# A hybrid decoder block on eight cores: software pipelines of the mixer made deeper, weights laid out in contiguous runs, and x tiles 4 to 15 loaded without a wait for the first weights

**Profiler page.** One profiled execution on the slowest core, in us unless ns is written; L12 is line 12 of the kernel. 1 busy time (PEld: TensorE's weight loads), 2 busy tenths in 40 slices (PEclk: granted clock), 3 DMA queues, 4 the chain that ended last, 5 costly groups with the idle time before them and its releaser, 6 DMA issues.

```text
span 2735.7 us, 40744 instructions; the slowest of 8 cores (2720.3 to 2735.7 us)
## 1 busy us (share of the span) xinstructions
PE 2464.0 (90%) x12686; PEld 1203.5 (44%) x12896; DVE 1557.3 (57%) x2436; ACT 806.0 (29%) x1628; POOL 555.7 (20%) x650
## 2 busy tenths in 40 slices
PE   3887889867778878999999999999999999999998
PEld 2434567723333333444444444444444444444443
DVE  4665786456676657777777702004778877720003
ACT  4533433455554542222222200002222222210002
POOL 0134665533332310111011011100101011011112
PEclk9988999999999998999999999999999999999999
DMA  9566947534566576866766696666999976775557
GB/s 254 131 102 109 113 77 104 129 112 119 145 169 170 155 188 101 139 87 83 93 87 84 93 176 108 106 104 111 162 169 172 182 92 84 93 116 77 77 77 254
DMA packets 479824, 342.29 MB, mean 125 GB/s; under 512 B 182016, under 2 KB 442496, under 8 KB 470656
## 3 DMA queue, kind: packets, MB, share of 16 engines
q0 software_dynamic: 260944, 173.10, 46.2%
q1 hardware_dynamic: 218672, 166.57, 23.0%
HBM read 406.65 MB, written 63.96 MB: 172 GB/s over the span
## 4 chain that ended last, share of the span: by engine, by line
PE 74%; DVE 8%; issue 6%; DMA 5%; ACT 4%; SPq 1%; POOL 1%; DVEq 0%; ACTq 0%; POOLq 0%
PE ps L650 37%; PE ps L676 22%; PE ps L617 3%; PE ps L441 2%; PE ps L452 2%; PE ps L554 2%; PE ps L463 2%; DMA ws.6_48<-w_in 1%; ACT hn.144_186 L1525 1%; PE ps L588 1%; DVE ast.26_68 L1018 1%; DMA raw.150_192<-w_up 1%; DVE ast.27_69 L1018 1%; DVE xr.140_182 L1069 1%; DVE xr.139_181 L1069 1%
## 5 line engine op out<-in xcount | busy, mean ns | idle before, releaser
L1177 DVE TENSOR_TENSOR hf.236_278<-ps,gpo.191_233 128x512 f32<-128x512 f32 x16 | 11.1, 691 | 252.0 <-ACT junk.146_188 L1574 238.3
L650 PE MATMUL ps<-hnT.145_187,wsm.155_197 128*128 128x512 bf16 x517 | 120.2, 379 | 0.6
L650 PE MATMUL ps<-hnT.145_187,wsm.154_196 128*128 128x512 bf16 x517 | 120.2, 379 | 0.6
L650 PE MATMUL ps<-hnT.145_187,wsm.153_195 128*128 128x512 bf16 x517 | 120.2, 379 | 0.6
L650 PE MATMUL ps<-hnT.145_187,wsm.152_194 128*128 128x512 bf16 x518 | 120.1, 379 | 0.5
L1115 DVE TENSOR_TENSOR wsm.155_197<-raw.151_193 128x1024 bf16<-128x1024 bf16 x110 | 74.7, 682 | 53.2 <-PE ps L676 47.6
L1574 ACT ACTIVATE ps<-ps 128x512 f32<-128x512 f32 x32 | 18.6, 582 | 291.9 <-DVE ev.177_219 L1170 140.6
L1574 ACT ACTIVATE junk.146_188<-ps 128x512 bf16<-128x512 f32 x16 | 9.6, 597 | 257.1 <-PE ps L676 257.1
L1809 POOL DMA_DIRECT2D raw.148_190<-w_gate x22 | 25.3, 1149 | 278.8 <-PE ps L650 210.7
L1115 DVE TENSOR_TENSOR wsm.152_194<-raw.148_190 128x1024 bf16<-128x1024 bf16 x110 | 74.7, 682 | 10.3 <-DMA raw.148_190<-w_gate 10.1
L1115 DVE TENSOR_TENSOR wsm.154_196<-raw.150_192 128x1024 bf16<-128x1024 bf16 x110 | 75.0, 682 | 7.6 <-DMA raw.150_192<-w_up 7.6
(11 more groups left out here) (1449 smaller groups left out, 6240.6 us busy)
## 6 DMA issues: line engine op xcount, KB each, us to landing
raw.148_190<-w_gate POOLq DMA_DIRECT2D x22, 1024.0 KB, 9.2
raw.149_191<-w_up POOLq DMA_DIRECT2D x22, 1024.0 KB, 9.2
raw.151_193<-w_gate POOLq DMA_DIRECT2D x22, 1024.0 KB, 11.8
raw.150_192<-w_up POOLq DMA_DIRECT2D x22, 1024.0 KB, 11.2
woscr<-w_o POOLq DMA_DIRECT2D x16, 512.0 KB, 9.9
xr.139_181<-x SPq DMA_DIRECT2D x8, 1024.0 KB, 5.9
xr.140_182<-x SPq DMA_DIRECT2D x8, 1024.0 KB, 6.5
hscr<-xr.139_181 SPq DMA_DIRECT2D x8, 1024.0 KB, 4.0
```

Of the source, the lines that this page charges most:

```text
L650: mi = mm(ps[:, (2 + p) % 8, :], lhsT=lhs[:, c, :], rhs=rhs[:, c, :], start=(c == 0), stop=(c == 7))
```

**Old kernel.**

| what | before |
|---|---|
| time, median of three | 2869.6 us |
| time of the profiled execution | 2737.35 us |
| its span, slowest of 8 cores (2720.3 to 2735.7) | 2735.7 us |
| TensorE busy | 2464.0 us (90%) |
| VectorE busy | 1557.3 us (57%) |
| ScalarE busy | 806.0 us (29%) |
| GpSimd busy | 555.7 us (20%) |
| mean granted TensorE clock, this core | 0.965 |
| chain that ended last | TensorE 74%, VectorE 8%, issue 6%, DMA 5%, ScalarE 4% |

**Task.**

```python
D_MODEL = 2048; SEQ = 2048; HEAD_DIM = 64; N_Q_HEADS = 16; N_KV_HEADS = 4; WINDOW = 128
D_SSM = 1024; SSM_GROUP = 16; N_SSM_GROUPS = 64; SSM_STATE = 64; D_IN = 2560; D_FF = 5632

xn = rms_norm(x, g_pre_mix)
q, k, v, u = split(xn @ w_in)                    # 1024 | 256 | 256 | 1024 columns
q, k = rotary(q, positions), rotary(k, positions)
attn = sliding_window_attention(q, k, v, sinks)  # window 128, blocks of 128 queries against 256 keys
# S5: per group of 16 channels, 64 complex states, s[t] = lambda * s[t-1] + Bbar u[t]
y = real(C s) + d_skip * u
z = gelu(y)
ssm = z * sigmoid(z @ w_glu + b_glu)
mixed = concat([rms_norm(attn, g_attn_out), rms_norm(ssm, g_ssm_out)])
h = x + rms_norm(mixed @ w_o, g_post_mix)
hn = rms_norm(h, g_pre_ffn)
ff = (silu(hn @ w_gate) * (hn @ w_up)) @ w_down
out = h + rms_norm(ff, g_post_ffn)
```

**Change tried.**

1. The weights `w_in`, `w_glu`, `w_gate`, `w_up` and `w_down` are laid out on the host so that one load reads one contiguous run per partition (16 KB for a `w_gate` slab in place of 16 runs of 1 KB). The u channels are permuted on the host as well, so that the u and z round trips read and write one 4 KB run per partition in one DMA in place of eight DMAs.
2. The state-space steps run one deeper: `bu` is two steps ahead in place of one, u has three buffers in place of two, the rotated q has eight in place of four, and VectorE and TensorE do the parts of a step in another order.
3. In the GLU and the output projection the attention pieces are handed on later: `values` comes at least 17.5 in place of 12.5 units of the table's time after `scores`, the softmax parts run one slot after their scores, `sumsq` lags four groups in place of two, and the residual of a row tile is split into two halves.
4. The first sums of the feed-forward (`xcomb`, `weight_sum`) are placed into the last steps of the output projection.
5. At the start, the constants and the preparation of the first state-space block come before the bulk of the x tiles, TensorE starts `u_group` after four x tiles in place of five, and x tiles 4 to 15 no longer wait for the first two weight loads.

The diff, cut to its core:

```diff
-K0 = 13
+K0 = 14
 SC = {}
 for _k in range(64):
-    SC[22 + 2 * _k if _k < K0 else 48 + _k - K0] = _k
+    SC[21 + 2 * _k if _k < K0 else 49 + _k - K0] = _k
...
-    while ztime(_a) < ztime(_z) + 12.5:
+    while ztime(_a) < ztime(_z) + 17.5:
         _a += 1
-    AVZ.setdefault(_a, []).append(SC[_z])
+    assert _a not in AVZ
+    AVZ[_a] = [SC[_z]]
 for _z in AVZ:
     for _k in AVZ[_z]:
         if _k % 4 == 3:
-            NORMZ.setdefault(min(_i for _i in (26, 34, 42, 48) if _i >= _z) if _z < 48 else _z, []).append(_k // 4)
+            NORMZ.setdefault(min(_i for _i in (28, 36, 44, 48) if _i > _z) if _z < 47 else _z + 1, []).append(_k // 4)
...
-    w_in = din("w_in", [D, 2560])
-    w_glu = din("w_glu", [1024, 1024])
+    w_in = din("w_in", [10, 128, 4096])
...
-    w_gate = din("w_gate", [D, DFF])
-    w_up = din("w_up", [D, DFF])
-    w_down = din("w_down", [DFF, D])
+    w_gate = din("w_gate", [22, 128, 4096])
+    w_up = din("w_up", [22, 128, 4096])
+    w_down = din("w_down", [44, 128, 2048])
...
-        uring = [sb("uring", SO + 4096 * i, [128, 8, 256], BF16) for i in range(2)]
+        uring = [sb("uring", o_, [128, 8, 256], BF16) for o_ in (SO, SO + 4096, c1 + 2944 + 4096)]
...
                 if p == 0:
-                    te.wait_ge(a_os, 64)
-                elif p < 8:
                     te.wait_ge(v_ad, 96)
                     te.wait_ge(a_ex, 64)
+                elif p in (6, 7):
+                    te.wait_ge(a_os, 57 + p)
+                elif p < 6:
+                    pass
...
-            for tt in range(5):
+            for tt in range(4):
                 x_tile(tt)
-            for n in range(11):
+            for n in range(4):
                 u_group(n)
-                x_tile(5 + n)
-            for n in range(11, 16):
+            for tt in range(4, 8):
+                x_tile(tt)
+            prep(0, 0)
+            for n in range(4, 12):
                 u_group(n)
-            prep(0, 0)
+                x_tile(4 + n)
+            for n in range(12, 16):
+                u_group(n)
             u_group(16)
             u_group(17)
             bu(0)
             u_group(18)
+            bu(1)
             ks = 2
             for S in range(32):
                 rot(S)
-                for i in HALF[2 * S]:
-                    filler(i)
                 if S in PREP_PE:
                     prep(PREP_PE[S], 2 * (S - 1))
                     ks += 2
+                    for i in HALF[2 * S]:
+                        filler(i)
                 if S > 0:
                     ssm_out(S - 1, ks)
-                if S < 31:
-                    bu(S + 1)
+                if S not in PREP_PE:
+                    for i in HALF[2 * S]:
+                        filler(i)
+                if S < 30:
+                    bu(S + 2)
...
-            for n in range(34):
+            for n in range(36):
                 z = 16 + n
-                for k in AVZ.get(z, ()) if n < 32 else ():
-                    values(k)
                 if n < 32:
+                    for k in AVZ.get(z, ()):
+                        values(k)
                     glu(n)
-                if n < 32 and z in SC:
-                    scores(SC[z])
-                if n >= 2:
-                    sumsq(n - 2)
+                    if z in SC:
+                        scores(SC[z])
+                if n >= 4:
+                    sumsq(n - 4)
...
-            def residual(tt):
+            def residual(tt, h):
+                hs = slice(1024 * h, 1024 * h + 1024)
                 ve.wait_ge(a_hr, 5 * tt + 2)
                 ve.wait_ge(d_xr[tt % 2], 16 * (tt // 2 + 1))
                 ve.wait_ge(v_ab, 4 * tt + 4)
                 xr = xrs[tt % 2]
-                stt(out=xr[:, :], in0=Ab[:, :], scalar=sc(26 + tt % 2), in1=xr[:, :], op0=ALU.mult,
+                stt(out=xr[:, hs], in0=Ab[:, hs], scalar=sc(26 + tt % 2), in1=xr[:, hs], op0=ALU.mult,
...
             consts()
             constants_a()
-            for tt in range(16):
+            constants_b()
+            for tt in range(4):
                 norm(tt)
                 if tt > 0:
                     x_evac(tt - 1)
-            x_evac(15)
-            constants_b()
             prep_a(0)
+            x_evac(3)
             prep_c(0)
             rope_tables()
+            for tt in range(4, 16):
+                norm(tt)
+                if tt > 4:
+                    x_evac(tt - 1)
+            x_evac(15)
             turn(0)
             for S in range(32):
+                if S < 31:
+                    turn(S + 1)
                 scan(S, 0)
+                sums(2 * S - 2)
                 if S > 0:
-                    for i in HALF[2 * S - 2]:
-                        if i >= 48:
-                            rope_sum(i - 48)
-                    for i in HALF[2 * S - 1]:
-                        if i >= 48:
-                            rope_a(i - 48)
+                    cosines(2 * S - 1)
                 scan(S, 1)
                 back(S)
                 if S > 0:
-                    for i in HALF[2 * S - 1]:
-                        if i >= 48:
-                            rope_sum(i - 48)
-                    for i in HALF[2 * S]:
-                        if i >= 48:
-                            rope_a(i - 48)
-                if S < 31:
-                    turn(S + 1)
+                    z_out(S - 1)
+                sums(2 * S - 1)
+                cosines(2 * S)
...
-            for n in range(32):
+            for n in range(33):
                 z = 16 + n
-                for k in AVZ.get(z, ()):
+                if n >= 1:
+                    gate(n - 1)
+                for k in AVZ.get(z - 1, ()):
                     if k % 2 == 1:
                         divide(k)
-                if n >= 1:
-                    gate(n - 1)
-                if z in SC:
-                    row_max(SC[z])
-                if n >= 11:
-                    scale(n - 11)
-            for n in range(21, 24):
-                scale(n)
-            gate(31)
-            for S in range(68):
-                if S >= 1 and S <= 64:
-                    out_gain(S - 1)
-                if S < 8:
-                    scale(24 + S)
+                if z - 1 in SC:
+                    row_max(SC[z - 1])
+                if n >= 13 and (n - 13) % 8 < 4:
+                    m = 8 * ((n - 13) // 8) + 2 * ((n - 13) % 8)
+                    scale(m)
+                    scale(m + 1)
+            for S in range(1, 65):
                 z = 48 + S
-                if S < 64:
-                    for k in AVZ.get(z, ()):
-                        if k % 2 == 1:
-                            divide(k)
-                    if z in SC:
-                        row_max(SC[z])
                 tt, cb = S // 4 - 1, S % 4
+                if tt >= 0 and cb == 1:
+                    residual(tt, 0)
+                out_gain(S - 1)
+                for k in AVZ.get(z - 1, ()):
+                    if k % 2 == 1:
+                        divide(k)
+                if z - 1 in SC:
+                    row_max(SC[z - 1])
                 if tt >= 0 and cb == 0:
                     row_sum(tt)
-                    residual(tt)
-                if tt >= 0 and cb == 2:
+                if tt >= 0 and cb == 1:
+                    residual(tt, 1)
+                if tt >= 0 and cb == 3:
                     h_norm(tt)
-            for n in range(5):
-                weight_sum(0, n)
-            xcomb(0)
+                if 2 <= S < 6:
+                    scale(20 + 2 * S)
+                    scale(21 + 2 * S)
+                if S == 59:
+                    for n in range(5):
+                        weight_sum(0, n)
+                if S in (60, 61, 62, 63):
+                    xcomb(0, (S - 60,))
+            xcomb(0, (4,))
+            residual(15, 0)
+            residual(15, 1)
+            for i in range(4):
+                collect(i)
...
-            for S in range(68):
+            for S in range(65):
                 z = 48 + S
-                if S >= 1 and S <= 64:
+                tt, cb = S // 4 - 1, S % 4
+                if S >= 1:
                     out_square(S - 1)
-                if z in SC:
-                    probs(SC[z])
-                for tt in NORMZ.get(z, ()):
-                    attn_norm(tt)
-                tt, cb = S // 4 - 1, S % 4
-                if tt >= 0 and cb == 0:
+                if z - 1 in SC and S >= 1:
+                    probs(SC[z - 1])
+                for t in NORMZ.get(z, ()):
+                    attn_norm(t)
+                if tt >= 0 and cb == 0 and S < 64:
                     out_rstd(tt)
-                if tt >= 0 and cb == 1:
+                if tt >= 0 and cb == 2:
                     h_rstd(tt)
+            copies(0)
+            out_rstd(15)
+            copies(1)
+            copies(2)
+            h_rstd(15)
...
```

(128 more changed lines are left out.)

202 lines of the change are left out of this document (103 added, 99 removed).

**After the run.** About level: a run takes 0.31% more time than it did.

The changed kernel takes 2751.5 us (median of 8 runs) beside 2745.07 us of the kernel before (8 runs). In some runs of either kernel the cores of one die are granted a lower clock and the time is longer (2869.6 and 3107.89 us ahead of the prediction are such runs); ratios and spans here leave them out. The ratio is 1.0031, with a 95% interval of 1.0021 to 1.0042: the changed kernel is 0.3% slower, some 8.5 us.

A forecast was written before the change was run, and what follows sets the result against it. TensorE was taken to bound the kernel. Gains of 85 + 30 + 5 = 120 us were to bring the 2736 us span to about 2616, stated as 2620 us, range 2555 to 2740 us.

The forecast's parts named there:

- 85 us between the state-space steps and the feed-forward: From 547 to 1094 us: later values, softmax and row sums remove short TensorE waits; 65 us idle time plus 20 us by clock.
- 30 us in the state-space steps: From 137 to 547 us: one more step of distance and a third u buffer give 30 us, clock included.
- 5 us at the start: Start: longer weight runs land sooner, but constants stand ahead of the first tiles; counted 0 to 10 us, taken as 5.
- strongest counter-case: Constants and preparation ahead of x tiles lengthen the start by 50 us, mixer waits stay; about 2800 us; slower given 0.04.
- The gain in the output projection: Within the 85 us: later slots should remove most waits, including 38.7 us for squares and 30.4 us for the divided accumulator.
- Its bound for the clock: From 547 to 1094 us: granted clock of 0.91 is worth up to 0.09 x 547 = 49 us more.
- For the feed-forward nothing was forecast: Feed-forward: TensorE busy 1588.77 of 1606 us at full clock, so contiguous weights relieve DMA engines but move nothing on the path.

**Why the prediction was wrong.**

The prediction said 2620 us, a gain of 120 us: 85 us between the state-space steps and the feed-forward, 30 us in the state-space steps, 5 us at the start. The kernel came out 0.3% slower, 2749.7 us of span against 2735.7.

**The main cause.** Two parts of the change each cost what other parts gained: the start became 36.6 us longer, because loads and norms of x stand behind work whose data comes late, and the output projection 28.3 us longer (364.6 to 392.9 us), because the divide of the attention pieces stands one slot later and TensorE waits 80.3 us for it. The state-space steps, the GLU and the passage to the feed-forward became 54.7 us shorter together. With the old order of the start put back the changed kernel had a span of 2713.5 us, with the divide put back into the slot of its values 2719.3 us, and with both 2686.4 us, against 2749.7 us. Even both together leave a gain of 49.3 us of the 120 us forecast: of the 85 us between the state-space steps and the feed-forward 32.7 us, of the 30 us in the state-space steps 15.4 us.

**The start, counted as a gain of 0 to 10 us, is the first step that failed: it was a loss of 36.6 us.** The prediction named the mechanism only as its strongest counter-case (the constants ahead of the tiles would lengthen the start by 50 us) and gave slower 4 in 100. What it did not do is follow the order of each in-order list. The diff puts a transpose and a store of computed data ahead of loads on the SyncE queue, and the constants ahead of the norms on VectorE and ScalarE. Tile 4 of x then goes out at 65.96 us and tile 9 at 110.19 us, and the first tile is normalized 30 us late. The queue order alone is worth 12 us of it: with only that mended the first state-space product came at 168.2 us, with the whole old start at 141.5 us, in the changed kernel at 180.3 us. The rest is the order of the work on the engines; the constants ahead of the tiles are the part of it that the trace shows (14 us of VectorE's list behind `ident`, the identity matrix for the transposes), but VectorE, ScalarE and TensorE were put back together. The run with the queue order also moved a load that the constants wait for, so the two shares are not exact.

**The gain in the output projection was the largest term, and the step that failed with it is the reading that its waits would go.** The prediction took the waits for squares (38.7 us) and for the divided accumulator (30.4 us) as waits that later slots would remove, since VectorE was busy 358 of 547 us and ScalarE 262. (Its bound for the clock, 0.09 x 547 = 49 us, was too wide as well: TensorE was busy only 421 us of that stretch, and 0.09 of those are 38 us.) The first went (2.9 us), the second grew to 80.3 us, because the change also placed the divide one slot later, behind the gain of a projection group that TensorE had only just finished. The Trainium skill, page "PSUM — Partial Sum Buffer", section "Engine vs sequencer instructions", says that the queues of ScalarE, VectorE and GpSimd are strict FIFO, and the trace agrees: the divide, whose input TensorE had finished at about 705 us, starts at 711.48 us, behind a residual that had waited 1.91 us for ScalarE and a gain of 0.69 us, and TensorE idles 3.78 us for it.

But undoing that did not give the forecast gain either. Four placements of the attention work were measured, and their projections took, on the slowest core and in the median of the eight, 364.6 and 365.3 us (the kernel before), 361.0 and 360.1 us (the divide put back), 362.8 and 361.2 us (also the start) and 360.0 and 356.5 us (also the norm of the attention tile one slot earlier). So 4 to 9 us were gained there, not tens. Each time the wait turned up elsewhere: 69 us for squares and divide in the kernel before; with the divide and the start put back 40.8 us for the divide, which waits for GpSimd's gain on the one `attn` buffer, and 18.7 us for the squares; with the norm earlier too 1.9 us for the divide, but 37.5 us for the squares and 24.1 us for the transposed softmax tiles, while VectorE stands 50.5 us before `h_norm`. The low share of busy time of VectorE (239 of 360 us) did not mean that the waits could be had. In these last two, once in each row tile a chain from VectorE to ScalarE, to GpSimd or back stops the in-order list of VectorE for 3 to 4 us, and everything behind it in the list is late. That such a chain sets the 360 us is what the moving waits suggest; no run took it away, so it stays open.

**The state-space steps had the right sign and too large a size.** Forecast 30 us, measured 19.9 us (306.3 to 286.4 us), 15 to 19 us in the runs with the old start, and 16.1 us between the medians of the cores. **The GLU and the passage to the feed-forward gave 18.7 and 16.1 us**, which is what is left of the 85 us: the sums for the scale no longer wait (18.8 to 3.6 us), and the first product starts 0.2 us after the last projection group in place of 16.3 us, where TensorE had waited 15.9 us for VectorE's first block sum. Part of that gain goes back at once: in its first 60 us the feed-forward of the changed kernel waits 6.1 us for evacuated products and weight sums, which the kernel before did not.

**For the feed-forward nothing was forecast, and nothing was gained.** It took 1698.6 us before and 1701.0 us after, and 1697.8 to 1700.8 us in the six experiments, while the mean DMA share in it fell from 0.72 to 0.59 and GpSimd's issue of a 1 MB slab from 1149 to 528 ns. The core read before is a slow one in this stage: the medians of the cores are 1693.7 and 1698.9 us, a loss of 5 us, as large as the new waits in its first 60 us.

**The removed waits for the first weights do nothing.** In the changed kernel the weights had landed at 19.4 and 27.2 us, and tile 4 was held by the queue until 65.96 us. They would also have been short: with the contiguous weights and the old order, tile 4 behind its wait goes at 21.41 us, in the kernel before at 34.68 us. With the old order of the start, the waits put back gave 0.9874 of the kernel before and left out 0.9875.

**What to carry to other kernels.**

Before crediting a reordering with the waits it addresses, walk every in-order list that it touches and ask, for each item moved ahead of another, when its own input is ready: one load behind a transpose of computed data, or one divide behind a gain that needs the group just issued, can return more than all the intended waits. A wait in the profile is a gain only if the engine that ends it would be free earlier; an engine busy two thirds of a stage can still be late, through a short chain that stops its list once in each tile. Where a change bundles many moves, forecast the stages one by one with a sign for each, and let the range hold the case that the gains are given back.

**What the runs showed of the hardware.**

Loads beside weights in larger runs landed later, and the weights sooner. With the order of the start and the waits of the kernel before, and contiguous `w_in` slabs, the two weight loads landed 19.0 and 27.6 us after their issue, against 32.3 and 39.5 us with the strided ones, while the 64 KB of `ident` landed at 16.1 us in place of 11.06 us, the row of gains 23.4 us after its issue in place of 11.9 us, and the first transpose came at 28.6 us in place of 18.9 us. The other cores show the same (`ident` at 13.1 to 16.2 us against 9.9 to 11.5 us). At that point the programs differ in the layout of the weights, and with it in the time that GpSimd takes to issue them (538 against 1165 ns). The Trainium skill, page "DMA: Bandwidth & Descriptors", section "Queues, rings and completion order", says that each DMA engine takes turns between the queues by whole packets. If longer runs make larger packets, the weights would get a larger share by that rule; the landing times agree with it, but no run here shows how a run is cut into packets.

The granted clock rose when the divide was put back: in the projection it was 0.90 with 80 us of waits for the divide, and 0.96 with 40 us, for about the same matmuls (TensorE busy 307.95 and 288.88 us, counts 1653 and 1658). So of the 30 us between these two windows (392 and 362 us), 19 us show as less busy time for the same work, and not as less idle time. The clock did not follow the sum of the idle time alone: with the norm of the attention tile one slot earlier as well TensorE was idle 66.9 us, less than the 73.1 us of the run with 0.96, and the clock was 0.94.
